# Weight stream of a streaming encoder: transfers of four units in place of two, and a ring of twelve slots in place of fourteen

## What was changed

From unit 96 to unit 211 one transfer carries four units (4 MB, 128 rows of 32 KB). The last six units stay as they were: two transfers of two, one of one, and the last unit in three pieces. At unit 96 the ring drops the slots of `more_raw` and is turned so that it begins with slot 4: the groups are slots 4 to 7, 8 to 11 and 0 to 3, in this order. A transfer still waits for the unit that was last in the last of its slots; for units 96 to 99 that is unit 95, for 100 to 103 unit 85, for 104 to 107 unit 89, for 108 to 111 unit 99. TensorE waits for the transfer that a unit belongs to.

```diff
-TRANSFERS = [(u,) for u in range(TWOS_FROM)] + [(u, u + 1) for u in range(TWOS_FROM, UNITS, 2)]
+LAST_FOUR = UNITS - 6
+TRANSFERS = ([(u,) for u in range(TWOS_FROM)] + [tuple(range(u, u + 4)) for u in range(TWOS_FROM, LAST_FOUR, 4)]
+             + [(u, u + 1) for u in range(LAST_FOUR, UNITS, 2)])
...
         if units_[0] == MORE_FROM:
             ring = [RAWS, RAWS + 1] + ring
+        if units_[0] == TWOS_FROM:
+            ring = [s for s in ring[ring.index(4):] + ring[:ring.index(4)] if s < RAWS]
+        last = None
         for u in units_:
             s = ring.pop(0)
             ring.append(s)
...
+FIRST_OF = {u: units_[0] for units_ in TRANSFERS for u in units_}
+
+
+def landed_slot(u):
+    return SLOT[FIRST_OF[u]]
 
 
 def landings(u):
 
-    signals = 0
-    for units_ in TRANSFERS:
-        signals += SLOT[units_[0]] == SLOT[u] - (u >= TWOS_FROM and u % 2)
-        if u in units_:
-            return signals
+    return sum(1 for units_ in TRANSFERS if units_[0] <= u and SLOT[units_[0]] == landed_slot(u))
...
-    TWO = {s: w_raw[:, s:s + 2, :] for s in range(0, RAWS, 2)} | {RAWS: more_raw[:, :, :]}
...
-                    sp.dma_start(TWO[s].rearrange("p a c -> p (a c)"), unit_rows(u, 0, 2 * UW)).then_inc(raw_landed[s], 16)
+                    n = len(units_)
+                    sp.dma_start(w_raw[:, s:s + n, :].rearrange("p a c -> p (a c)"),
+                                 unit_rows(u, 0, n * UW)).then_inc(raw_landed[s], 16)
...
             def weights(u):
-                two = u >= TWOS_FROM and u % 2
-                pe.wait_ge(raw_landed[SLOT[u] - two], 16 * landings(u))
+                pe.wait_ge(raw_landed[landed_slot(u)], 16 * landings(u))
                 return RAW[SLOT[u]]
```

More of the change, by code:

```diff
@@ L104 @@
 assert TWOS_FROM % 2 == 0 and MORE_FROM % 2 == 0
-TRANSFERS = [(u,) for u in range(TWOS_FROM)] + [(u, u + 1) for u in range(TWOS_FROM, UNITS, 2)]
+LAST_FOUR = UNITS - 6
+TRANSFERS = ([(u,) for u in range(TWOS_FROM)] + [tuple(range(u, u + 4)) for u in range(TWOS_FROM, LAST_FOUR, 4)]
+             + [(u, u + 1) for u in range(LAST_FOUR, UNITS, 2)])
+assert (LAST_FOUR - TWOS_FROM) % 4 == 0
 def slot_table():
@@ L127 @@
 SLOT, BEFORE_TRANSFER = slot_table()
-assert all(SLOT[a] % 2 == 0 and SLOT[b] == SLOT[a] + 1 for a, b in TRANSFERS[TWOS_FROM:])
+assert all(SLOT[u] == SLOT[t[0]] + i for t in TRANSFERS[TWOS_FROM:] for i, u in enumerate(t))
+FIRST_OF = {u: units_[0] for units_ in TRANSFERS for u in units_}
+def landed_slot(u):
+    return SLOT[FIRST_OF[u]]
 def landings(u):
-    signals = 0
-    for units_ in TRANSFERS:
-        signals += SLOT[units_[0]] == SLOT[u] - (u >= TWOS_FROM and u % 2)
-        if u in units_:
-            return signals
+    return sum(1 for units_ in TRANSFERS if units_[0] <= u and SLOT[units_[0]] == landed_slot(u))
 JOBS = {
```

## What the kernel has to compute

```python
def merge_and_ffn(x, a_out, pooled, ga, gb, w_attn_up, w_pool, pool_scale, w_out,
                  g_mix_post, g_ffn_pre, w_ff1, w_ff2, g_ffn_post):
    br_a = a_out @ w_attn_up
    br_b = jnp.einsum('btgc,gcd->btgd', pooled.reshape(B, T, POOL_GROUPS, POOL_GW),
                      w_pool).reshape(B, T, D_MODEL) * pool_scale
    m = jax.nn.sigmoid(ga) * br_a + jax.nn.sigmoid(gb) * br_b
    x = x + rmsnorm(m @ w_out, g_mix_post)
    h = rmsnorm(x, g_ffn_pre)
    z = jnp.square(jax.nn.relu(h @ w_ff1))
    return x + rmsnorm(z @ w_ff2, g_ffn_post)

def reference(...):
    h = rmsnorm(x, g_mix_pre)
    q, k, v, logf, u, ga, gb = split_projection(h, w_in, b_f)   # h @ w_in, 2048 x 8208
    a_out = fox_prompt(q, k, v, logf)        # or fox_sample, with 256 cached rows
    pooled, pool_new = multi_scale_pool(...)
    x = merge_and_ffn(x, a_out, pooled, ga, gb, ...)
```

## Baseline

| | |
|---|---|
| median of 3 runs | 716.35 us (714.41 to 716.84) |
| profiled execution, its time | 713.83 us |
| its span on the slowest core | 711.9 us (cores 708.7 to 711.9) |
| TensorE matmul busy | 575.0 us (81%) |
| TensorE weight load busy | 260.2 us (37%) |
| moved by DMA | 236.30 MB, mean 332 GB/s |
| chain that ended last | DMA 56%, TensorE 42%, issue 1% |
| transfers of two units, issue to landing | 52 into `w_raw`, 38.7 us; 8 into `more_raw`, 38.2 us |

### One profiled run, no edit

One profiled execution on the slowest core, in us unless ns is written; L12 is line 12 of the kernel. 1 busy time (PEld: TensorE's weight loads), 2 busy tenths in 40 slices (PEclk: granted clock), 3 DMA queues, 4 the chain that ended last, 5 costly groups with the idle time before them and its releaser, 6 DMA issues.

```text
span 711.9 us, 6487 instructions; the slowest of 8 cores (708.7 to 711.9 us)
## 1 busy us (share of the span) xinstructions
PE 575.0 (81%) x2648; PEld 260.2 (37%) x2648; DVE 51.5 (7%) x122; ACT 46.3 (6%) x85; POOL 11.7 (2%) x25
## 2 busy tenths in 40 slices
PE   4899999999999999959676777676776676667765
PEld 3566563333333453323222222222222222444543
DVE  4321100100001301021000000000000000000001
ACT  2100001000002030110000010000000000000000
POOL 1000000000000110000000000000000000000000
PEclk9999999999999979988999889999999999999997
DMA  8999999999999999999999999999999999999993
GB/s 258 330 339 335 337 335 331 335 342 337 339 342 332 333 326 339 335 342 345 343 342 342 347 340 338 340 344 348 344 343 345 347 341 346 342 341 348 337 342 109
DMA packets 25963, 236.30 MB, mean 332 GB/s; under 512 B 2933, under 2 KB 4085, under 8 KB 5712
## 3 DMA queue, kind: packets, MB, share of 16 engines
q1 hardware_dynamic: 23760, 231.25, 95.5%
q10 hardware_dynamic: 1520, 2.37, 1.0%
q0 software_dynamic: 656, 2.29, 0.9%
HBM read 234.77 MB, written 1.12 MB: 331 GB/s over the span
## 4 chain that ended last, share of the span: by engine, by line
DMA 56%; PE 42%; issue 1%; SPq 0%; DVE 0%; DVEq 0%; ACT 0%; ACTq 0%
DMA w_raw<-w_all 56%; PE ps L486 18%; PE ps L565 8%; PE ps L469 7%; PE ps L803 2%; PE ps L570 1%; PE ps L715 1%; PE ps L609 1%; PE ps L680 0%; PE ps L581 0%; PE ps L577 0%; PE ps L604 0%; PE ps L445 0%; PE ps L501 0%; PE ps L509 0%
## 5 line engine op out<-in xcount | busy, mean ns | idle before, releaser
L486 PE MATMUL ps<-w_raw,h_n 128*64 128x512 f32 x432 | 109.9, 654 | 45.2 <-DMA w_raw<-w_all 45.2
L486 PE MATMUL ps<-w_raw,ht 128*64 128x512 f32 x384 | 89.6, 613 | 0.0
L486 PEld LDWEIGHTS ps<-w_raw,h_n 128*64 128x64 f32 x432 | 36.8, 149 | 113.4 <-issue 113.4
L486 PE MATMUL ps<-w_raw,z_t 128*64 128x512 f32 x224 | 57.7, 661 | 24.1 <-DMA w_raw<-w_all 24.1
L803 PE MATMUL ps<-w_raw,z_t 128*64 128x256 f32 x416 | 55.4, 426 | 26.3 <-DMA w_raw<-w_all 26.3
L469 PE MATMUL ps<-ht,w_raw 128*128 128x272 f32 x256 | 63.1, 406 | 12.1 <-DMA w_raw<-w_all 11.9
L469 PEld LDWEIGHTS ps<-ht,w_raw 128*128 128x128 f32 x256 | 49.6, 196 | 24.8 <-issue 14.6
L565 PE MATMUL ps<-w_raw,ht 128*128 128x512 f32 x128 | 57.0, 598 | 0.0
L803 PEld LDWEIGHTS ps<-w_raw,z_t 128*64 128x64 f32 x416 | 38.0, 154 | 43.7 <-issue 34.9
L486 PEld LDWEIGHTS ps<-w_raw,ht 128*64 128x64 f32 x384 | 26.5, 140 | 56.3 <-issue 56.2
L486 PEld LDWEIGHTS ps<-w_raw,z_t 128*64 128x64 f32 x224 | 19.6, 150 | 61.9 <-issue 61.9
(11 more groups left out here) (181 smaller groups left out, 220.8 us busy)
## 6 DMA issues: line engine op xcount, KB each, us to landing
w_raw<-w_all SPq DMA_DIRECT2D x52, 2048.0 KB, 38.7
w_raw<-w_all SPq DMA_DIRECT2D x92, 1024.0 KB, 21.3
more_raw<-w_all SPq DMA_DIRECT2D x8, 2048.0 KB, 38.2
more_raw<-w_all SPq DMA_DIRECT2D x5, 1024.0 KB, 26.8
x_all<-x_t SPq DMA_DIRECT2D x3, 576.0 KB, 14.5
kt_s<-ck ACTq DMA_DIRECT2D x1, 1024.0 KB, 31.7
vc<-cv POOLq DMA_DIRECT2D x1, 1024.0 KB, 11.8
later<-later ACTq DMA_DIRECT2D x1, 608.0 KB, 14.2
```

The costliest lines, as they stand in the source:

```text
L486: last = pe.matmul(out[c * BLK:(c + 1) * BLK, :], stationary(k), raw[:, cols], start=(k == 0), stop=(k == nk - 1))
```

## Measured

The edit cost 1.5% of the run time.

With transfers of four the kernel takes 726.91 us (median, 724.88 to 727.73), before 716.17 us: a ratio of 1.0154, 95% interval [1.0138, 1.0171], or 10.7 us more. The forecast was 722.3 us, 6 us more.

The account below looks back on a forecast made before the run. The prediction took the full DMA queue to bound the kernel, so the end follows the bytes. +7.8 us for the hole less 1.8 us for longer rows gave +6.0 us: 722.3 us, range 718.7 to 725.5.

Parts of the forecast that it names:

- a hole in the DMA queue: At unit 96 nothing can be issued until TensorE has used unit 95; landing 7.8 us later than before.
- longer rows: Between units 99 and 215, rows of 32 KB in place of 16 KB gain 1.8 us, at most 3.6.
- the stream of weights sets the end: From unit 96 TensorE waits for weights and DMA is full, share 1.00, so the end follows the bytes.
- three groups of four feed the stream behind it: After units 96 to 99, four units cost TensorE 7.3 us; the 8 MB queued behind them cover 24 us.
- the tail takes nothing: At the last units, the tail keeps its pairs and pieces; no term in the sum.
- The landing of units 96 to 99: First transfer of four lands at 348.4 us, 7.8 us later than 98/99 at 340.6 us before.
- the use of unit 95: Ahead of the first transfer of four, TensorE has used unit 95 at 334.4 us (330.76 + 3.65).
- the loss stays: After units 96 to 99 land, three groups suffice and the 7.8 us lost there remain to the end.

## Review

### Why the forecast had the direction and missed the size

The forecast was 6.0 us more: 7.8 us for a hole in the DMA queue, less 1.8 us for longer rows. 10.7 us were measured.

**The main cause.** The turned ring gives units 96 to 99 the slots that unit 95 was the last to fill, and the queue is in order, so nothing is issued until TensorE has used unit 95. On the two cores looked at closely the DMA engines run nearly empty for 8 and 13 us, and as the rest of the kernel waits for weights, the time is not won back. With the turn alone taken out, the kernel with transfers of four takes 0.9995 of the time before [0.9981, 1.0009]; with only the hole put into the old kernel, it takes 1.0159 [1.0122, 1.0197]; the whole change takes 1.0154 [1.0138, 1.0171]. So the hole is the whole loss, to within about 1 us.

**What was right.** That the stream of weights sets the end; that slot 7 puts a hole into it; that three groups of four feed the stream behind it (341 to 343 GB/s on the eight cores from 360 to 680 us, and no loss once the turn is out); that the tail takes nothing (it is 0.7 us shorter than before). The landing of units 96 to 99 was put at 348.4 us, 7.8 us late; the mean of the eight cores is 348.7 us, 8.4 us later than the mean before. That these agree so closely is in part luck: the cores lie between 345.6 and 352.4 us, and core 0, for which the sum was made, has 346.0 us. The forecast put the use of unit 95 at 334.4 us and the landing 14.0 us behind it; on the mean of the cores the issue that follows that use came at 333.7 us and the landing some 15 us later, so two smaller errors cancel.

**The first step that failed: the gain from longer rows.** The forecast saw 337 GB/s in the part with rows of 8 KB and 344 GB/s in the part with 16 KB, took the difference for an effect of the row, allowed half of it again to 32 KB, 3.6 us, and took half of that, 1.8 us. Two stretches of a kernel differ in more than one thing. Transfers of four without the turn, with rows of 32 KB, kept to 0.9995, and pairs of 16 KB rows in the same slots at the same waits to 0.9997; from unit 99 to unit 211 they take 343.4 and 342.6 us, and the kernel before 343.5 us. No gain shows, and the sum misses its 1.8 us. What bounds the stream may be shared by two cores and not a cost per row of one: core 4 has 413 and 419 GB/s in the 10 us in which it restarts ahead of core 5, and 343 GB/s once both stream. This is argued from the traces; in the second half of those 10 us, by its own time, core 5 already shows 360 GB/s, and no run stopped one core of a pair. The Trainium skill, "HBM Reference", section Specifications (TRN2), says that the two cores of a domain share about 716 GB/s, some 358 each, and that a core alone gets about 425. The trace is in line with it, with 343 GB/s in the steady stream and 413 to 419 GB/s in those two rough windows. "DMA: Bandwidth & Descriptors", section Specifications, in the Trainium skill, sets 512 B as the least transfer for the full rate; by that figure rows of 16 KB had nothing left to gain. The runs agree, with 343.4 us for rows of 32 KB and 343.5 us for rows of 16 KB.

**The second step that failed: nothing lost behind the landing.** The forecast took 7.8 us at the landing of units 96 to 99 and said that the loss stays, so it put at nothing what the stream loses after that. In the two profiled executions the mean of the eight cores is 8.4 us late at that landing, 11.7 us late at the landing of unit 211, and 11.1 us late at the end (721.8 against 710.7 us). So 3.4 us more are lost behind the landing, and 0.7 us come back in the tail. The sum is 8.4 + 3.4 - 0.7 = 11.1 us, where the medians differ by 10.7 us.

The first 1.0 us of the 3.4 is lost up to the landing of unit 103, in a slow restart. For 17 us cores 4 and 5 run at 309 and 326 GB/s, on the mean 318, which against 343 GB/s is 17 x 25 / 343 = 1.2 us; without the turn the same two cores have 342 GB/s in this window. In the old kernel with the hole alone the rates are the same 309 to 326 GB/s, and 0.9 us are lost. Why the rate stays low for 17 us is open.

The other 2.4 us are lost between units 103 and 211. This stretch takes 333.3 us in the changed kernel, 331.0 us in the kernel before, 331.2 us with transfers of four and no turn, and 330.5 us with the hole alone in the old kernel. So neither the long transfers nor the hole alone slowed it in these traces. Each figure is the mean of eight cores in one execution, and the cause is open.

**The slowest core.** The time is that of the slowest core, and the hole does part the cores of a pair. The core that issued first, by its own time, has units 96 to 99 in 13.2 to 14.9 us, its partner in 16.1 to 16.5 us: they land 3.4 us late on core 4 and 13.1 us late on core 5. In all four pairs, in the changed kernel and in the old one with the hole, the core that issued first ended first. But this adds next to nothing to the loss. The slowest core is 2.8 us behind the mean of the eight over nine executions of the changed kernel, and 2.6 us over twelve of the kernel before. The profiled execution before was an even one, with 1.2 us (711.9 against 710.7), and 2.3 us faster than its median; so the two profiled executions lie 13.7 us apart where the medians differ by 10.7.

### What to carry to other kernels

When a ring of slots is cut anew in the middle of a stream, look up for each of the first transfers which user it waits for: in an in-order queue, one transfer that waits for the unit just ahead of it empties the engines, though all slots behind it are free. Begin with the slots that come free first; here that one line is worth 1.5%. Do not read a gain from longer rows out of two stretches of one kernel: run the longer rows with all waits equal. And do not price the spread of the cores from one execution of each kernel: compare it over several.

### What was not expected of the hardware

A gap in the stream that comes at slightly different times on two cores of a pair does not cost both the same. The first to come back has its 4 MB in 13.2 to 14.9 us, the other in 16.1 to 16.5 us. At the end the two cores of a pair lie 3.7 us apart on the mean of nine executions, and 3.3 us in two executions of the old kernel with the hole alone. In the kernel before it is 1.9 us (twelve executions), and with transfers of four and no turn 1.5 us (ten). The slowest core is hardly further behind the mean of the eight for it.

Nor do the DMA engines of two cores run dry at the same point of their own time: on core 4 their busy share is 0.91 from 320 to 325 us and 0.06 from 325 to 333 us; on core 5 it is still 0.17 in those 8 us.
